# One projection tile of a hybrid encoder layer: made between the turns of the input tokens, or behind all of them

## The chip, the cores and the metric

The kernel runs on one core of one Trainium2 chip. The metric is the device time of one execution, in microseconds. The core's engines run side by side and meet only at semaphores: TensorE (PE: matrix products and transposes), VectorE (DVE), ScalarE (ACT), GpSimd (POOL), and SyncE (SP), which issues most transfers.

## The reference

A layer of a bidirectional encoder works on two groups of tokens, 2048 and 256 of width 1024, which the kernel treats as one list of 2304:

```
h = rmsnorm(x, norm1_g);  z = h @ w_in            # 1024 -> 1792 columns
y = concat[pool_mixer(z), (rg_lru fwd + bwd) * gelu(gate), conformer_conv(z)]
x = x + y @ w_out
x = x + expert_choice_ffn(rmsnorm(x, norm2_g))    # 16 experts, 1024 -> 1408 -> 1024
out = rmsnorm(x, final_g)
```

Only the first line is touched here. The Conformer part takes two groups of columns of z, `a` and `g`, forms `a * sigmoid(g)`, and convolves it over 31 neighbouring tokens, channel by channel.

## The kernel before

**Tiles.** The tokens are 18 tiles of 128 (NT = 18). For `h @ w_in` the tokens are also cut into five segments (`SEG`, NS = 5): four of 512 tokens, which is four tiles each, and one of 256. The columns of `w_in` are 14 tiles of 128. A projection tile ("z tile") is one such column tile for all 2304 tokens: per segment eight float32 products over the 1024 inputs (KD = 8), accumulated in the PSUM bank that has the segment's number. The profile shows each product as two MATMUL instructions, so a segment is 16.

**The input stage.** Each token tile passes these steps, and the engines work on neighbouring tiles at once:

- SP loads 128x1024 of x into a ring of four buffers (`n1_load`, L401); the load of tile t waits until tile t - 4 is normed.
- ACT squares and sums it (`rms`, L674) and takes the root (L675).
- DVE takes the reciprocal (L1188) and writes the normed rows, `n1_h` (L1190), into one of two buffers.
- PE turns it: eight 128x128 transposes into two PSUM banks (`turn`, L923), of the banks 4 to 7. A turn waits for the normed tile and for the evacuation of the turn two tiles back.
- ACT copies one bank (L681) and DVE the other (L1195) into `normT`, the turned tokens from which all z tiles are made.

Each engine goes through the tiles in program order. ACT does squares and root of tile t, then the copy of tile t - 1; DVE the same with its own steps. So the squares of tile t + 1 stand in ACT's queue behind its copy of tile t - 1.

**Where the first z tile is made.** PE has a loop over the four full segments. One round turns four tiles; behind the third of them, which is the turn of tile 4s + 4, the four tiles of segment s are turned and copied, and PE makes segment s of the first z tile, `G_A0` (L944). Behind the loop PE waits for the last copies, makes the fifth segment (`z_tile` with `done=NS - 1`, L969), and goes on with the z tiles G_G0, G_A1, G_G1, G_P0 and so on, all by `z_tile` at L969. These weights lie in a ring of two (`w_ring`): the first two are loaded ahead of most tokens (L396), and a further one when the tile two places back is finished (`seg_full`).

**What follows.** ACT copies each finished segment from PSUM to `rows` (`evac`, L706), G_A0 as it is, G_G0 through a sigmoid. When all ten segments of these two are out (`seg_out`), DVE multiplies them (L1252) and runs the first 31-tap convolution (L1255, L1258), and then the second. In PE's order a segment of a z tile waits for the copy of the same segment of the z tile before.

The other stages are: gates and scans of the RG-LRU, four tiles, each made in a loop round; the product with `w_out`; the choice of tokens; and the 16 experts, which fill the span from 1080 us to 2800 us.

Of the kernel before, what the change touches and what calls it, by code (L numbers as in the profile page):

```python
# [32 lines left out]
KD = D // P  # L33
# [25 lines left out]
NS = len(SEG)  # L59
# [30 lines left out]
def wait(eng, sem, value):  # L90

    if isinstance(value, int) and value <= 0:
        return
    eng.wait_ge(sem, value)
# [35 lines left out]
def encoder_layer(nc, x, consts, vecs, norm1_g, w_in, pool_w, lru_wa, lru_wx, conv_pw_w, w_out,  # L130
                  norm2_g, router_w, w_gate, w_up, w_down, final_g, y):
    ctx = ExitStack()
    with ctx:
# [46 lines left out]
        normT = lower.take("normT", [P, KD, T], F32)  # L180
        w_ring_at = lower.at
        w_ring = lower.take("w_ring", [P, 2, KD, P], F32)
# [82 lines left out]
        ps = ctx.enter_context(nc.psum_tensor("ps", [P, 8, 512], F32))  # L265
# [32 lines left out]
        n1_eva, n1_evd = sem_of("n1_eva"), sem_of("n1_evd")  # L298
        sp_ready, sp_set, bf_set = sem_of("sp_ready"), sem_of("sp_set"), sem_of("bf_set")
        rows_zeroed = sem_of("rows_zeroed")  # L300
        w_ld = [sem_of(f"w_ld{p}") for p in range(2)]
        seg_full, seg_out = sem_of("seg_full"), sem_of("seg_out")
# [612 lines left out]
        def _(pe):  # L915
            e = pe
# [9 lines left out]
            def n1_tile(t, p, k):  # L926
                e.wait_ge(n1_hr, t + 1)
                wait(e, n1_eva, t - 1)
                wait(e, n1_evd, t - 1)
                src = lambda k: n1_h[:, p, k * P:(k + 1) * P]  # L930
                turn(4 + 2 * p, src, (0, 4))
                turn(5 + 2 * p, src, (4, 8)).then_inc(n1_tr, 1)
# [3 lines left out]
            with e.Fori(0, NS - 1) as s:  # L936
                for q in range(4):
                    n1_tile(4 * s + q + 2, q % 2, 0)
                    if q == 2:
                        wait(e, n1_eva, 4 * s + 4)  # L940
                        wait(e, n1_evd, 4 * s + 4)
                        e.wait_ge(w_ld[0], 16)
                        for k in range(KD):
                            ins = e.matmul(ps[:, bass.ds(s, 1), :].rearrange("p a n -> p (a n)"),  # L944
                                           w_ring[:, 0, k, :], normT[:, k, bass.ds(512 * s, 512)],
                                           start=k == 0, stop=k == KD - 1)
                        ins.then_inc(seg_full, 1)
            e.wait_ge(n1_eva, NT)
            e.wait_ge(n1_evd, NT)

# [10 lines left out]
            def z_tile(g, n_tile, between=(), done=0):  # L961

                slot = n_tile % 2 if isinstance(n_tile, int) else n_tile[1]
                for s, (t0, c0, n) in enumerate(SEG):
                    if s < done:
                        continue
                    wait(e, seg_out, NS * (g - 1) + s + 1)
                    for k in range(KD):
                        ins = e.matmul(ps[:, s, 0:n], w_ring[:, slot, k, :], normT[:, k, t0:t0 + n],  # L969
                                       start=k == 0, stop=k == KD - 1)  # L970
                    ins.then_inc(seg_full, 1)
                    for at, work in between:
                        if at == s:
                            work()

            def z_first(g, n, between=()):
                e.wait_ge(w_ld[n % 2], 16 * (n // 2 + 1))
                z_tile(g, n, between)
# [14 lines left out]
                    e.matmul(ps[:, s, 0:n], mean_w, rows[:, (0, 3)[i], c0:c0 + n],  # L993
                             start=True, stop=True).then_inc(seg_full, 1)

            z_tile(G_A0, 0, done=NS - 1)
            for n, g in ((1, G_G0), (2, G_A1), (3, G_G1), (4, G_P0)):
                z_first(g, n)
            mean_of(0, 0, 1, 2)
            z_first(G_P1, 5, between=((2, lambda: mean_of(0, 3, 4)),))  # L1000
# [98 lines left out]
            for g in range(2):  # L1099
                ins = e.transpose(ps[:, 6, g * E:(g + 1) * E], thr_row[:, g, :], cst[0:E, C_IDENT:C_IDENT + E])  # L1100
# [575 lines left out]
```

## Time and profile before

| | us |
|---|---|
| median of 3 runs | 2844.59 (2843.25 to 2845.52) |
| the profiled execution | 2845.1 |
| its span | 2843.3 |
| PE busy in the span | 2520.5 (89%) |
| DVE busy in the span | 1738.2 (61%) |
| ACT busy in the span | 1135.3 (40%) |

The rows are read so: engine, line, operation, written tile, read tiles. A row of the timeline begins with its start and length in microseconds; instructions of one kind are merged (x16 is sixteen), and where an engine was idle before, brackets say for how long and what released it. A row of the chain of waits is a piece of the work that ended last, followed back from the end. The granted clock of PE stands in tenths or parts of full speed: 1.00 is 2.4 GHz and 0.50 is 1.2 GHz.

### The profile page before, as it was taken

The page shows a single profiled execution, that of the slowest core. Times are in us where ns is not written, and L with a number is a line of the kernel's source. Part 1 is how long each engine was busy: PE and PEld are TensorE (multiplying, and loading weights), DVE is VectorE, ACT ScalarE, POOL GpSimd, SP SyncE. Part 2 cuts the span into 40 slices and gives each one's busy share as a digit, 9 for nine tenths or more (in the row PEclk, how much of TensorE's full clock was granted, in tenths as well). Part 3 has the DMA queues.
Part 4 walks back from the last instruction along what each step waited for, and adds up shares of the span by engine and source line. Part 5 has one row for each costly group of instructions (what it writes and reads, how often), then busy time and mean ns, then how long its engine had stood idle before and what let it go on. Part 6 is the DMA issues. An engine that isn't in the chain of part 4 may idle for free.

```text
span 2843.3 us, 43270 instructions
## 1 busy us (share of the span) xinstructions
PE 2520.5 (89%) x15947; PEld 2210.3 (78%) x15947; DVE 1738.2 (61%) x2191; ACT 1135.3 (40%) x1532; POOL 584.4 (21%) x369
## 2 busy tenths in 40 slices
PE   6997689991899729999999999999999999999980
PEld 4443245551788619999999999999999999999980
DVE  5499737777233466666666666666657657657534
ACT  4100274444122204445445445445445445444433
POOL 0007312223000011213213213213213213213210
PEclk9998899995899859999999999999999999999995
DMA  5000021112544316668668668668668668668638
GB/s 169 15 22 8 0 83 32 33 39 73 166 163 148 97 46 175 159 191 209 163 191 212 159 186 214 163 187 212 164 180 219 158 181 221 163 174 222 168 80 275
DMA packets 641858, 406.74 MB, mean 143 GB/s; under 512 B 27840, under 2 KB 620992, under 8 KB 640704
## 3 DMA queue, kind: packets, MB, share of 16 engines
q1 hardware_dynamic: 614080, 366.96, 44.7%
q0 software_dynamic: 27648, 37.77, 6.9%
q8 instruction: 115, 1.88, 0.3%
q14 instruction: 15, 0.12, 0.0%
HBM read 348.04 MB, written 56.62 MB: 142 GB/s over the span
## 4 chain that ended last, share of the span: by engine, by line
PE 72%; DVE 15%; issue 5%; ACT 3%; DMA 2%; SPq 1%; POOL 0%; DVEq 0%; ACTq 0%; POOLq 0%
PE ps L1149 34%; PE ps L1166 18%; PE ps L969 9%; DVE rows L1258 7%; PE ps L1039 6%; DVE w_l L1475 2%; DVE xT L1533 1%; DMA y<-fin_y 1%; PE ps L923 1%; PE ps L1056 1%; PE ps L944 1%; PE ps L957 1%; ACT rows L794 1%; ACT w_h L862 1%; SPq L515 1%
## 5 line engine op out<-in xcount | busy, mean ns | idle before, releaser
L1149 PE MATMUL ps<-x_h,w_l 128*128 128x288 f32 x2816 | 829.9, 295 | 20.0 <-issue 20.0
L1149 PE MATMUL ps<-x_l,w_h 128*128 128x288 f32 x2816 | 828.5, 294 | 0.0
L1149 PE MATMUL ps<-x_h,w_h 128*128 128x288 f32 x2816 | 828.3, 294 | 0.0
L1475 DVE TENSOR_TENSOR w_l<-raw,w_h 128x1024 fp32r<-128x1024 f32 (+1 forms) x480 | 637.6, 1328 | 280.6 <-ACT w_h L862 280.0
L862 ACT ACTIVATE w_h<-raw 128x1024 fp32r<-128x1024 f32 (+1 forms) x480 | 546.1, 1144 | 501.4 <-PE ps L1166 303.2
L1149 PEld LDWEIGHTS ps<-x_h,w_l 128*128 128x128 f32 x2816 | 528.9, 188 | 20.1 <-issue 20.1
L1149 PEld LDWEIGHTS ps<-x_l,w_h 128*128 128x128 f32 x2816 | 529.1, 188 | 0.0
L1149 PEld LDWEIGHTS ps<-x_h,w_h 128*128 128x128 f32 x2816 | 529.0, 188 | 0.0
L652 POOL DMA_INDIRECT resid<-y_rows,idx_cur x144 | 250.8, 1742 | 975.6 <-ACT y_rows L877 940.2
L1166 PE MATMUL ps<-h_h,w_l 128*128 128x288 f32 x1408 | 415.4, 295 | 6.7 <-DVE h_l L1550 6.7
L1166 PE MATMUL ps<-h_h,w_h 128*128 128x288 f32 x1408 | 413.9, 294 | 0.0
L1166 PE MATMUL ps<-h_l,w_h 128*128 128x288 f32 x1408 | 413.8, 294 | 0.0
L969 PE MATMUL ps<-normT,w_ring 128*128 128x512 f32 (+1 forms) x1056 | 409.0, 549 | 1.9 <-ACT rows L794 1.0
L969 PEld LDWEIGHTS ps<-normT,w_ring 128*128 128x128 f32 x1056 | 201.3, 191 | 208.6 <-issue 200.1
L637 POOL DMA_INDIRECT gathered<-tokens,idx_next x144 | 153.1, 1063 | 642.1 <-issue 440.5
L1166 PEld LDWEIGHTS ps<-h_h,w_l 128*128 128x128 f32 x1408 | 264.1, 188 | 10.2 <-DVE h_l L1550 10.2
L1166 PEld LDWEIGHTS ps<-h_l,w_h 128*128 128x128 f32 x1408 | 264.2, 188 | 0.0
L1166 PEld LDWEIGHTS ps<-h_h,w_h 128*128 128x128 f32 x1408 | 264.1, 188 | 0.0
L1258 DVE SCALAR_TENSOR_TENSOR rows<-rows,vec 128x2320 f32<-128x2320 f32 x60 | 204.8, 3413 | 2.1
L888 ACT ACTIVATE sig<-ps 128x288 f32<-128x288 f32 x176 | 72.4, 411 | 291.0 <-PE ps L1149 290.9
L1039 PE MATMUL ps<-wo_h,mix_l 128*128 128x512 f32 x288 | 118.6, 412 | 66.5 <-DVE mix_l L1365 66.5
L1573 DVE STREAM_TRANSPOSE y_rows<-ps 128x288 f32<-128x288 f32 x128 | 61.9, 483 | 173.4 <-PE ps L1166 172.3
(213 smaller groups left out, 2474.2 us busy)
## 6 DMA issues: line engine op xcount, KB each, us to landing
raw<-w_gate SPq DMA_DIRECT2D x176, 512.0 KB, 4.2
raw<-w_up SPq DMA_DIRECT2D x176, 512.0 KB, 4.1
raw<-w_down SPq DMA_DIRECT2D x128, 704.0 KB, 5.5
n_x<-x SPq DMA_DIRECT2D x18, 512.0 KB, 4.1
mix_in<-mixed SPq DMA_DIRECT2D x18, 512.0 KB, 4.5
s_x<-x SPq DMA_DIRECT2D x18, 512.0 KB, 5.3
resid<-s_r SPq DMA_DIRECT2D x18, 512.0 KB, 3.3
tokens<-s_h SPq DMA_DIRECT2D x18, 512.0 KB, 5.0
```

The lines of the kernel that those rows point to most:

```text
L515: e.dma_start(router[BLK * r:BLK * r + BLK, 2 * q + h, :], router_w[at:at + BLK, :]).then_inc(gain_b_ld, 16)
L637: e.indirect_dma_start(gathered[:, c, :], None, token_parts, bass.IndirectOffsetOnAxis(ap=idx_next[:, c:c + 1], axis=0)).then_inc(x_got[c ...
L652: e.indirect_dma_start(resid_parts, bass.IndirectOffsetOnAxis(ap=idx_cur[:, c:c + 1], axis=0), y_rows[:, c, :], None, compute_op=ALU.add). ...
L862: e.activation(w_h[:, m % SPLIT, 0:k * P], raw[:, m % RAW, 0:k * P], ACT.Copy).then_inc(hi_done, 1)
L888: e.activation(sig[:, j % 2, :], ps[:, 2 * (j % 2), 0:SLOTS], ACT.Sigmoid).then_inc(sig_done, 1)
L969: ins = e.matmul(ps[:, s, 0:n], w_ring[:, slot, k, :], normT[:, k, t0:t0 + n], start=k == 0, stop=k == KD - 1)
L1039: ins = e.matmul(ps[:, 2 * p + h, :], lhs[:, p, k, :], rhs[:, k, cols], start=n == 1, stop=n == 3 * KD)
L1149: ins = e.matmul(ps[:, bank, 0:SLOTS], lhs(k), rhs[:, k, 0:SLOTS], start=m == 1, stop=m == 3 * KD)
L1166: ins = e.matmul(ps[:, bank, 0:SLOTS], lhs(k), rhs[:, k, 0:SLOTS], start=m == 1, stop=m == 3 * KF)
L1258: ins = e.scalar_tensor_tensor(out=rows[:, c, mid], in0=rows[:, v, LO - 15 + k:HI - 15 + k], scalar=tap(k), in1=rows[:, c, mid], op0=ALU.m ...
L1475: e.tensor_tensor(w_l[:, m % SPLIT, 0:k * P], raw[:, m % RAW, 0:k * P], w_h[:, m % SPLIT, 0:k * P].bitcast(F32), ALU.subtract).then_inc(lo ...
L1573: e.transpose(y_rows[:, :, BLK * dd:BLK * dd + BLK], ps[:, 2 + dd % 2, 0:SLOTS].rearrange("p (c n) -> p c n", n=BLK)).then_inc(rel, 1)
```

## The change

The four full segments of G_A0 leave the loop over the turns. G_A0 is made whole by `z_first`, with all five segments, behind the last turn and the last copies, as the next four z tiles are. `z_first` also holds the wait for the weights. Products, order of sums and banks stay the same.

```
             with e.Fori(0, NS - 1) as s:
                 for q in range(4):
                     n1_tile(4 * s + q + 2, q % 2, 0)
-                    if q == 2:
-                        wait(e, n1_eva, 4 * s + 4)
-                        wait(e, n1_evd, 4 * s + 4)
-                        e.wait_ge(w_ld[0], 16)
-                        for k in range(KD):
-                            ins = e.matmul(ps[:, bass.ds(s, 1), :].rearrange("p a n -> p (a n)"),
-                                           w_ring[:, 0, k, :], normT[:, k, bass.ds(512 * s, 512)],
-                                           start=k == 0, stop=k == KD - 1)
-                        ins.then_inc(seg_full, 1)
             e.wait_ge(n1_eva, NT)
             e.wait_ge(n1_evd, NT)
...
-            z_tile(G_A0, 0, done=NS - 1)
-            for n, g in ((1, G_G0), (2, G_A1), (3, G_G1), (4, G_P0)):
+            for n, g in ((0, G_A0), (1, G_G0), (2, G_A1), (3, G_G1), (4, G_P0)):
                 z_first(g, n)
```

## Rows read from the trace of the kernel before

**Rows 1.** The page, the chain that ended last: shares by engine, by line.
```profile
PE 72%; DVE 15%; issue 5%; ACT 3%; DMA 2%; SPq 1%; POOL 0%; DVEq 0%; ACTq 0%; POOLq 0%
PE ps L1149 34%; PE ps L1166 18%; PE ps L969 9%; DVE rows L1258 7%; PE ps L1039 6%; DVE w_l L1475 2%; DVE xT L1533 1%; DMA y<-fin_y 1%; PE ps L923 1%; PE ps L1056 1%; PE ps L944 1%; PE ps L957 1%; ACT rows L794 1%; ACT w_h L862 1%; SPq L515 1%
```

**Rows 2.** The chain in order of time, 79 to 700 us: start, length, what.
```profile
79.14 34.62 PE ps L969 x96
```

**Rows 3.** DVE's timeline, 83 to 125 us.
```profile
114.21 2.58 DVE L1252 TENSOR_TENSOR rows<-rows 128x2320 f32<-128x2320 f32 x1 [30.26 <-ACT rows L706]
```

**Rows 4.** PE's timeline, 0 to 82 us.
```profile
20.19 1.97 PE L923 MATMUL ps<-cst,n_h 128*128 128x128 f32 x8 [0.22 <-DVE n_h L1190]
21.95 7.95 PE L944 MATMUL ps<-normT,w_ring 128*128 x16
29.74 1.91 PE L923 MATMUL ps<-cst,n_h 128*128 128x128 f32 x16
34.62 3.38 PE L923 MATMUL ps<-cst,n_h 128*128 128x128 f32 x16 [2.97 <-DVE n_h L1190]
37.83 7.03 PE L944 MATMUL ps<-normT,w_ring 128*128 x16
44.70 1.91 PE L923 MATMUL ps<-cst,n_h 128*128 128x128 f32 x16
49.58 1.07 PE L923 MATMUL ps<-cst,n_h 128*128 128x128 f32 x8 [2.96 <-DVE n_h L1190]
51.38 1.97 PE L923 MATMUL ps<-cst,n_h 128*128 128x128 f32 x8 [0.74 <-DVE n_h L1190]
53.14 7.72 PE L944 MATMUL ps<-normT,w_ring 128*128 x16
60.70 1.91 PE L923 MATMUL ps<-cst,n_h 128*128 128x128 f32 x16
65.57 3.78 PE L923 MATMUL ps<-cst,n_h 128*128 128x128 f32 x16 [2.96 <-DVE n_h L1190]
69.14 8.25 PE L944 MATMUL ps<-normT,w_ring 128*128 x16
77.23 1.04 PE L923 MATMUL ps<-cst,n_h 128*128 128x128 f32 x8
79.14 3.04 PE L969 MATMUL ps<-normT,w_ring 128*128 128x256 f32 x13 [0.88 <-DVE normT L1195]
```

**Rows 5.** DVE's timeline, 0 to 90 us.
```profile
10.88 1.28 DVE L1190 SCALAR_TENSOR_TENSOR n_h<-n_x,rstd,gain_a 128x1024 f32<-128x1024 f32 x1
22.08 0.16 DVE L1188 RECIPROCAL rstd<-sdev 128x1 f32<-128x1 f32 x1 [1.25 <-ACT sdev L675]
22.28 1.28 DVE L1190 SCALAR_TENSOR_TENSOR n_h<-n_x,rstd,gain_a 128x1024 f32<-128x1024 f32 x1
48.05 1.28 DVE L1190 SCALAR_TENSOR_TENSOR n_h<-n_x,rstd,gain_a 128x1024 f32<-128x1024 f32 x1
52.94 1.28 DVE L1190 SCALAR_TENSOR_TENSOR n_h<-n_x,rstd,gain_a 128x1024 f32<-128x1024 f32 x1
78.30 0.69 DVE L1195 COPY normT<-ps 128x512 f32<-128x512 f32 x1 [6.61 <-PE ps L923]
```

**Rows 6.** ACT's timeline, 0 to 82 us.
```profile
22.86 1.05 ACT L674 ACTIVATE n_sq<-n_x 128x1024 f32<-128x1024 f32 x1
```

**Rows 7.** The input loads, 18 of 512 KB: time from issue to landing.
```profile
DMA to landing us min/median/max: 3.5/4.1/8.6
```

**Rows 8.** Stretches of 1 us: busy PE, PEld, DVE, ACT, POOL; granted clock; DMA share; GB/s.
```profile
20.00:21.00 1.00, 0.81 (x4) 0.81 (x5) 0.82 (x2) 0.82 (x2) 0.00 (x0) 1.00 0.82 320
34.00:35.00 1.00, 0.38 (x2) 0.41 (x3) 1.00 (x3) 0.67 (x3) 0.00 (x0) 0.52 0.00 0
37.00:38.00 1.00, 1.00 (x8) 1.00 (x7) 0.40 (x1) 1.00 (x2) 0.00 (x0) 0.77 0.76 229
71.00:72.00 1.00, 1.00 (x3) 0.38 (x2) 0.70 (x2) 0.00 (x0) 0.00 (x0) 0.71 0.00 0
```

## The prediction

> **What bounds the kernel now.** I read the page's chain of waits first. PE holds 72% of it, most in the experts' products (L1149, L1166), far behind this change. The turns (L923) and the segments made between them (L944) hold 1% each [rows 1]. So the whole question is how many microseconds the input stage passes on to what follows.
>
> The chain by time shows how. From 79.14 us on it is one piece of PE, 34.62 us of L969 without a gap: the fifth segment of G_A0 and all of G_G0 [rows 2]. DVE's timeline shows what waits behind: DVE is idle for 30.26 us until ACT has brought out the last segment of G_G0, and starts the convolutions at 114.21 [rows 3]. Nothing is buffered there, so a shift of the time at which PE begins G_A0's fifth segment, 79.14 us now, should shift DVE's start and the chain behind it by as much. I look for that one time in the changed kernel.
>
> Then PE's timeline of the input stage. Four blocks of L944 stand in it, at 21.95, 37.83, 53.14 and 69.14; behind each, turns that had queued up run at once, and then PE waits some 3 us for DVE's normed tile [rows 4]. While a block runs, the other engines come to rest, but not at once: a part of the next tiles' norming is done under it. That is the cover that the change gives up.
>
> **Removed: the four blocks.** Each lasts from its start to the next turn: 29.74 - 21.95 = 7.79, 44.70 - 37.83 = 6.87, 60.70 - 53.14 = 7.56, 77.23 - 69.14 = 8.09 [rows 4]. The sum is 30.3 us. They go from the middle of the stage.
>
> **Added: four segments at its end.** At full clock 34.62 us hold one half segment and four and a half, five in all [rows 2], so 6.92 us each; four cost 27.7 us. Nothing on the chain can run beside them: all tokens are turned by then, DVE has only small constants to compute, and its convolution needs G_G0, which is behind them in PE's queue. PE comes to them from turns with pauses, so it may start at the low clock. The first block now took 7.79 instead of 6.92, the third 7.56, the fourth 8.09 and the second 6.87 [rows 4]: a loss of 0 to 1.2 us. The windows show the fourth at granted 0.5 until about 71.6, and the clock back at 37.5 before the second [rows 8]. The lower end is 0. For the upper end I take the longest stretch of work that stayed slow, from 65.57 to 71.6, 6.0 us; wholly in segments it would lose 3.0. I take 1.0, near the first and fourth block. Together 28.7 us.
>
> **Moved closer: the turns.** With no block between them, the pace of the stage is that of its loop. The norming of tile t + 1 waits in ACT's queue behind the copy of tile t - 1, which waits for that turn. So a loop of two tiles runs: copy, squares (1.05) [rows 6], root, reciprocal (0.16), norming (1.28) [rows 5], turn, copy. Before the first block the trace shows it undisturbed. The normed tiles 1 and 5 begin at 10.88 and 22.28 [rows 5]: 11.40 us for two rounds, 5.70 each; the even tiles beside them give 5.75 and I take 5.73 as the slow round. In these rounds a turn of eight takes 1.97 us, while behind a block sixteen take 1.91 [rows 4]: the turns of the slow rounds run at the low level of the clock, although the window at 20 us records 1.00 [rows 8]. I hold the durations against that entry. With a fast turn (the one of 1.07 at 49.58 [rows 4]) the round from tile 11 to tile 13 took 52.94 - 48.05 = 4.89 us [rows 5]. These are the two ends.
>
> Which one applies depends on the clock. Five turns from 8.79 to 22 us left it slow. But two slow turns close together, 3.38 us from 34.62 on, brought it up at 37.5 [rows 4, 8], two others of 3.78 us from 65.57 on did not, and a pause of 2.97 us had taken it down at 34.0. So without blocks I expect it to go up and down; I put a third of the rounds at the fast end, nearer to the slow one, because the undisturbed stretch was all slow. That is 5.73 - 0.84 / 3 = 5.45 us.
>
> From tile 5 to tile 17 are six rounds: 22.28 + 6 x 5.45 = 55.0 is the start of the last norming. It lasts 1.28, and the last turn, slow, 1.97. Behind the turn come the last copy and the waits, 0.87 from the end of the last turn (78.27) to 79.14 [rows 4, 5]. PE begins G_A0 at 59.1 us. Six slow rounds give 60.8, six fast ones 55.7 (54.8 with a fast last turn too).
>
> **Transfers and other queues.** No instruction of SP, ACT, DVE or POOL changes, but the loads are asked for faster, at 512 KB per 2.8 us. The load of tile t is issued at the end of norming t - 4; four tiles take 11.5 us, of which the last 3.0 lie between the start of t's squares and the end of its norming. So a landing within 8.5 us is hidden; the median is 4.1 and the worst 8.6, among the first loads with all constants and weights beside them [rows 7]. I put nothing for it; with all landings at 8.6, four tiles would take 12.0, and the stage 1.6 us more. ACT's copies of G_A0, and the tables ACT loads there, get earlier relative to PE and need no cover. The weights were loaded long before; the next load of them waits for the whole of G_A0, as now, and has all of G_G0's 31 us to land.
>
> **Sum.** 59.1 + 28.7 = 87.8 us for the time at which the fifth segment begins, against 79.14: 8.7 us later. Put otherwise, the turns' part shrinks by 20.0 and 28.7 are added. On the profiled execution's own time, 2845.1, that is 2853.8; the median of the runs is 0.5 below that execution, so 2853.3.
>
> **A rule about the clock.** The rows above show slow turns over the first 13 us, at a PE that is busy two thirds of the time. The Trainium skill ("TensorE: Matmul & The Clock Gate", What's actually happening) says that the throttled state is the default and that activity releases it. Read strictly, the denser turns of the new stage would release it for good. The trace agrees only in part, as a pause of 2.97 us took it back. This is the first rival.
>
> **Rivals.**
>
> *The clock stays up through the turns.* For it: the rise at 37.5 from two turns alone. Against: the first 13 us, and pauses of over 1 us in every round, longer still when turns are fast. PE begins at 54.8 and loses nothing in the first segment: 54.8 + 27.7 = 82.5, 3.4 us later: 2848.0.
>
> *The clock stays low through the turns, and for the longest stretch of the first segments* or the loads are late (1.6). 60.8 + 27.7 + 1 to 3 = 89.5 to 91.5, or 91.1 with late loads: 10.4 to 12.4 us later, 2855.0 to 2857.0. For it: all undisturbed rounds are slow. Against: the rise at 37.5.
>
> *Not slower: the stage falls back on DVE's own pace.* If the loop of two tiles isn't what holds it once PE is free, and ACT and DVE overlap fully, a tile costs DVE 0.16 + 1.28 + 0.69 = 2.13 us at most [rows 5]. Twelve tiles are 25.6, so PE begins at 22.28 + 25.6 + 1.28 + 1.0 + 0.87 = 51.0, and 51.0 + 27.7 = 78.7, 0.4 us earlier than 79.14: 2844.2, no change. It decides from a pace of 2.1 us a tile. Against it: ACT's order, and DVE idle 1.25 us for the root in each round [rows 5].
>
> *The shift isn't passed on whole.* The clock also goes up and down behind the stage; a shift by 9 us meets it at other moments, worth about one lost or won start of 1 us each way, at several places: up to 3 us to either side.
>
> **Chances.** The forecast, with PE's start of the fifth segment 7 to 10 us later, 0.56; clock up, 0.16; clock low or late loads, 0.20; DVE's pace, 0.04; something outside these 0.04. For the range I take 2848 from the first rival, and 2857.5, the end of the second with little added. About 0.2% (5.7 us) is what a measurement of this kernel can tell from no change. The first rival is within it, and so is DVE's pace; with the near edge of the forecast (some 0.02) that makes 0.22 for the same. Faster by over 0.2% gets 0.03, from what is outside, and slower 0.75.
>
> **What would show it.** In the changed profile: L944 is gone; the normed tiles keep rounds of 4.9 to 5.7 us with turns of eight in both sizes; G_A0's first matmul at L969 at 57 to 61 us; its fifth segment at 86 to 90; DVE's first product at about 123 instead of 114.21, and everything behind with the same offset. I am wrong if turns follow each other at 2.1 us or less, if ACT waits for input loads past tile 1, or if DVE's start is later by 9 us and the end is not.

## The result, and the profile after

| | before | after |
|---|---|---|
| median, us | 2844.51 (2842.28 to 2846.18, 8 runs) | 2852.72 (2849.65 to 2854.98, 8 runs) |
| the profiled execution | 2845.1 | 2851.91 |
| its span | 2843.3 | 2850.1 |

The changed kernel is slower, by 8.2 us between the medians: the ratio is 1.0029, with a 95% interval from 1.0019 to 1.0039, which is 5.4 to 11.1 us. The forecast was 8.7 us later on the profiled execution and a time of 2853.3.

The line numbers move by about ten behind the change: a z tile is now L960 (L969 before), the norming L1180 (L1190), DVE's first product L1242 (L1252). This is PE's timeline of the input stage (start, length, what, and in brackets the idle time before with its releaser), to be read against [rows 4]:

```profile
12.55 1.97 PE L923 MATMUL ps<-cst,n_h 128*128 128x128 f32 x8 [1.36 <-DVE n_h L1180]
15.05 1.54 PE L923 MATMUL ps<-cst,n_h 128*128 128x128 f32 x8 [0.53 <-DVE n_h L1180]
18.36 1.06 PE L923 MATMUL ps<-cst,n_h 128*128 128x128 f32 x8 [1.76 <-DVE n_h L1180]
20.25 1.97 PE L923 MATMUL ps<-cst,n_h 128*128 128x128 f32 x8 [0.83 <-DVE n_h L1180]
...
54.65 1.97 PE L923 MATMUL ps<-cst,n_h 128*128 128x128 f32 x8 [1.05 <-DVE n_h L1180]
57.24 1.97 PE L923 MATMUL ps<-cst,n_h 128*128 128x128 f32 x8 [0.63 <-DVE n_h L1180]
60.05 70.39 PE L960 MATMUL ps<-normT,w_ring 128*128 128x512 f32 x175 [0.83 <-ACT normT L681]
```

The queued pairs of turns are gone. From 20.25 us on every turn of eight takes 1.94 to 1.97 us, with a pause of 0.6 to 1.3 us before it. PE begins G_A0 at 60.05, with all five of its segments still to make. DVE's timeline has the two normings that bound the six rounds (tiles 5 and 17), and the first product, which stood at 114.21 [rows 3]:

```profile
21.72 1.28 DVE L1180 SCALAR_TENSOR_TENSOR n_h<-n_x,rstd,gain_a 128x1024 f32<-128x1024 f32 x1
55.90 1.28 DVE L1180 SCALAR_TENSOR_TENSOR n_h<-n_x,rstd,gain_a 128x1024 f32<-128x1024 f32 x1
...
124.45 2.58 DVE L1242 TENSOR_TENSOR rows<-rows 128x2320 f32<-128x2320 f32 x1 [59.56 <-ACT rows L706]
```

(55.90 - 21.72) / 6 = 5.70 us a round. Wide stretches of the same profile show the clock (columns as in [rows 8]: busy PE, PEld, DVE, ACT, POOL, then granted clock, DMA share, GB/s):

```profile
20.00:40.00 20.00, 13.70 (x56) 10.98 (x56) 14.51 (x23) 12.73 (x29) 0.00 (x0) 0.50 0.65 197
40.00:60.00 20.00, 13.69 (x56) 10.98 (x56) 13.67 (x23) 12.02 (x27) 0.28 (x3) 0.50 0.37 109
60.00:64.00 4.00, 3.96 (x5) 1.81 (x6) 2.47 (x17) 1.53 (x3) 0.00 (x0) 0.52 0.01 2
64.00:70.00 6.00, 6.00 (x15) 2.66 (x14) 0.76 (x6) 0.60 (x1) 0.00 (x0) 1.00 0.01 3
```

PE is busy 68% of the time. From 20 us on it is at 1.2 GHz (0.50) through all the turns and the first 3.8 us of G_A0 (the clock is back at 63.8; the mean of 60 to 64 is 0.52). The chain by time then has nine full segments' worth of PE in one piece, four more than the piece of [rows 2]:

```profile
60.05 63.97 PE ps L960 x160
```

DVE's first product is 10.2 us later, but the span is only 6.8 us longer. The other 3.4 us came back later in this one execution; what the profiles tell of them stands with the second profiles below.

### The profile page after: what moved, and what is told of

Read it like the earlier page. It is cut to its first block, busy times and chain, and to the rows that moved or that the text cites. A ratio compares the mean times of both kernels' runs of the same rounds, so it can differ in the third digit from the quotient of the medians.

```text
span 2850.1 us, 43234 instructions
## 1 busy us (share of the span) xinstructions
PE 2527.1 (89%) x15947; PEld 2214.5 (78%) x15947; DVE 1736.8 (61%) x2191; ACT 1135.7 (40%) x1532; POOL 584.4 (21%) x369
## 4 chain that ended last, share of the span: by engine, by line
PE 72%; DVE 15%; issue 5%; ACT 4%; DMA 2%; SPq 1%; POOL 0%; DVEq 0%; ACTq 0%; POOLq 0%
PE ps L1139 34%; PE ps L1156 18%; PE ps L960 10%; DVE rows L1248 7%; PE ps L1029 6%; DVE w_l L1465 2%; DVE xT L1523 1%; PE ps L923 1%; DMA y<-fin_y 1%; PE ps L1046 1%; ACT rows L794 1%; PE ps L948 1%; ACT w_h L862 1%; SPq L515 1%; DVE sig L1546 0%
## 5 line engine op out<-in xcount | busy, mean ns | idle before, releaser
L960 PE MATMUL ps<-normT,w_ring 128*128 128x512 f32 (+1 forms) x1120 | 437.7, 553 | 1.8 <-ACT rows L794 1.0
L960 PEld LDWEIGHTS ps<-normT,w_ring 128*128 128x128 f32 x1120 | 214.0, 191 | 224.4 <-issue 215.9
```

## The experiments

Each kernel was timed beside the kernel before on the same chip, whose medians there were 2844.1 to 2844.5. Differences from the kernel before are taken against those; differences from the changed kernel are between medians of two measurements.

**Half of the change.** Segments 0 and 1 stay in the loop.

```
-            with e.Fori(0, NS - 1) as s:
+            with e.Fori(0, 2) as s:
                 for q in range(4):
                     n1_tile(4 * s + q + 2, q % 2, 0)
                     if q == 2:
                         ...
+            with e.Fori(0, 2) as s:
+                for q in range(4):
+                    n1_tile(4 * s + q + 10, q % 2, 0)
-            z_tile(G_A0, 0, done=NS - 1)
+            z_tile(G_A0, 0, done=2)
```

> Segments 0 and 1 of G_A0 stay between the turns, 2 and 3 are made behind the last copies. My theory: each segment that leaves the turns shortens them by what was not hidden (some 4.8 us) and adds 6.9 us behind them, so half the move costs about half: PE begins G_A0's third segment at about 68 to 70 us, DVE's first product comes about 5 us later than in the kernel before (119 us), and the median is 3 to 5 us above before. Rival, that the cost is one of the clock at the end of the turns and not of the segments: two segments moved cost nearly as much as four, 8 us. Rival, that the moved segments have no cover to lose: nothing, 0 us.

Measured: 2847.49 (11 runs) against 2844.45, ratio 1.0012 (1.0003 to 1.0021), so 3.0 us. PE's and DVE's timelines:

```profile
68.51 46.99 PE L972 MATMUL ps<-normT,w_ring 128*128 128x512 f32 x112 [0.88 <-DVE normT L1198]
...
119.41 2.58 DVE L1255 TENSOR_TENSOR rows<-rows 128x2320 f32<-128x2320 f32 x1 [46.10 <-ACT rows L706]
```

DVE's product is 5.2 us later, half of 10.2. The cost goes by the segment, and both rivals, 8 us and 0 us, fall: the interval is 0.9 to 6.0 us.

**A pure delay.** The kernel before with two useless segments between the last copies and the fifth one.

```
+            for again in range(2):
+                for k in range(KD):
+                    e.matmul(ps[:, 7, :], w_ring[:, 0, k, :], normT[:, k, 1536:2048],
+                             start=k == 0, stop=k == KD - 1)
             z_tile(G_A0, 0, done=NS - 1)
```

> The kernel before with two more segments of eight products (made of the tokens of segment 3 and read by nobody) between the last copies and G_A0's fifth segment: a pure delay of PE by 13.8 us at full clock. If a shift of that point is handed on whole, the median is 13.8 us above before. If later stages take part of it back as a fixed share, as the 3.5 us of 10.3 in the profiles would be read, about 9 us. If they take back or add a few us by where the clock's changes happen to meet the work, 13.8 with 2 to 3 us either way, and the offset of DVE's instructions changes in few steps at places where the granted clock differs.

Measured: 2857.04 (5 runs), ratio 1.0047 (1.0033 to 1.006), so 12.6 us of the 13.8. DVE's first product:

```profile
128.04 2.58 DVE L1256 TENSOR_TENSOR rows<-rows 128x2320 f32<-128x2320 f32 x1 [43.98 <-ACT rows L706]
```

That is 13.8 us after 114.21. The interval is 9.4 to 17.1 us. A fixed share taken back would have given 9 us, just outside it; the median has the delay handed on, but for 1.2 us.

**PE kept busy between the turns.** The changed kernel with products of constants behind each turn.

```
                 turn(5 + 2 * p, src, (4, 8)).then_inc(n1_tr, 1)
+                for k in range(4):
+                    e.matmul(ps[:, 0, 0:P], ident, cst[:, C_ONES:C_ONES + P], start=True, stop=True)
```

> The changed kernel with four 128x128 products behind each turn (identity by a block of ones, into bank 0, read by nobody), so that PE has hardly a pause between turns. If the low clock of the turns is part of the cost, the clock goes up within the first turns, turns of eight take 1.07 us instead of 1.97, a round of two tiles 4.9 us instead of 5.7, PE begins G_A0 at 55 to 56 us instead of 60.05 and loses nothing in its first segment: 5 to 6.5 us faster than the changed kernel, 2 to 3 above before. If the clock does not matter there, the rounds stay at 5.7 us or get longer by the added products, and the time stays 8 us above before or more.

Measured: 2846.06 (11 runs), ratio 1.0005 (0.9996 to 1.0014), which is 6.7 us below the changed kernel's median. PE's timeline (the added products are L934), one wide stretch, and the chain:

```profile
12.31 1.97 PE L923 MATMUL ps<-cst,n_h 128*128 128x128 f32 x8
14.07 1.38 PE L934 MATMUL ps<-cst 128*128 128x128 f32 x8
15.29 1.04 PE L923 MATMUL ps<-cst,n_h 128*128 128x128 f32 x8
...
51.70 1.09 PE L923 MATMUL ps<-cst,n_h 128*128 128x128 f32 x8 [0.52 <-DVE n_h L1182]
```
```profile
36.00:53.00 17.00, 13.87 (x115) 12.63 (x114) 14.20 (x21) 11.70 (x26) 0.14 (x2) 1.00 0.48 150
```
```profile
53.69 62.03 PE ps L962 x160
```

Adding work made it faster. From 8.81 to 17 us PE runs without a pause, and the clock goes up during the added products at 14.07: the turn at 15.29 takes 1.04 us. It stays up, though PE still pauses by up to 0.9 us between the turns. The six rounds are 4.8 us on average, PE begins G_A0 at 53.7 instead of 60.05, and the 160 matmuls take 62.03 instead of 63.97 us. So the low clock costs the changed kernel 6.4 us in the turns and 1.9 in the first segment. Without that, it would be no slower than this measurement can tell (the interval is -1.1 to 4.0 us).

Two things differ at once here: the pauses are shorter, and what fills them are products and not turns. Which of them keeps the clock up, no run separates. That products are not needed to bring it up is shown below, by pairs of turns.

**The opposite: finer pieces between the turns.**

```
-            with e.Fori(0, NS - 1) as s:
+            for q in range(2):
+                n1_tile(q + 2, q % 2, 0)
+            with e.Fori(0, NS - 2) as s:
                 for q in range(4):
-                    n1_tile(4 * s + q + 2, q % 2, 0)
+                    n1_tile(4 * s + q + 4, q % 2, 0)
+                    if q == 0:
+                        wait(e, n1_eva, 4 * s + 4)
+                        ...
+                    part(s, 2 * q, 2 * q + 2)
...
-            for n, g in ((0, G_A0), (1, G_G0), (2, G_A1), (3, G_G1), (4, G_P0)):
+            z_tile(G_A0, 0, done=NS - 1)
+            for n, g in ((1, G_G0), (2, G_A1), (3, G_G1), (4, G_P0)):
```

The edit is shown against the changed kernel. `part(s, k0, k1)` makes the products k0 to k1 - 1 of segment s. The last two turns follow behind the loop in the same way, with two products each, and behind them the last four products of segment 3 in one piece.

> The opposite of the change: the same eight products of each full segment, but two behind each of four turns instead of eight behind one. If the cover is what counts, PE works without long pauses at full clock, a tile costs it 1.0 us of turn and 1.73 of products, so a round of two tiles 5.5 us with the segments inside, PE begins the fifth segment at 60 to 64 us instead of 79.14, DVE's first product comes at 95 to 99 us, and the kernel is 15 to 19 us faster than before. If ACT and DVE wait for PE as long as they do behind a whole segment, the time stays where it is before, within 3 us.

Measured: 2826.07 (4 runs), ratio 0.9936 (0.9921 to 0.9951): 18.4 us faster than before. PE's timeline and a wide stretch:

```profile
41.19 1.04 PE L923 MATMUL ps<-cst,n_h 128*128 128x128 f32 x8
42.06 1.88 PE L938 MATMUL ps<-normT,w_ring 128*128 x4
43.78 1.04 PE L923 MATMUL ps<-cst,n_h 128*128 128x128 f32 x8
...
62.77 52.56 PE L982 MATMUL ps<-normT,w_ring 128*128 128x256 f32 x138
```
```profile
27.00:57.00 30.00, 30.00 (x139) 18.17 (x138) 23.07 (x34) 20.68 (x45) 0.00 (x0) 1.00 0.49 155
```

A tile takes 43.78 - 41.19 = 2.59 us with its share of a segment inside, less than the 2.85 that the changed kernel takes for the turn alone. PE has no pause and the full clock; the norming is wholly under it. Two things make up the gain. From 20 us to the fifth segment the kernel before needs 58.95 us, of which PE is idle for 10.5 [rows 4, the brackets]; this one needs 42.74 with no idle time. The other 5.7 us are the same turns and products at a clock that is low for less of the time.

**ACT's copy one tile later.** The changed kernel, but the squares of a tile no longer stand behind the turn two tiles back: ACT copies tile t - 2, and not t - 1, behind the squares of tile t.

```
-                if not (isinstance(t, int) and t == 0):
-                    n1_evac(t - 1, 1 - p)
+                if not (isinstance(t, int) and t < 2):
+                    n1_evac(t - 2, p)
             ring_tiles(e, n1_tile, step, 4)
+            n1_evac(NT - 2, 0)
             n1_evac(NT - 1, 1)
```

> The changed kernel, but ACT does squares and root of tile t and then the copy of tile t - 2 instead of t - 1, so that the norming of a tile no longer stands behind a turn in ACT's queue. If the loop of two tiles through ACT's order sets the pace of the turns, as I worked it out, the pace falls from 2.85 us a tile to what DVE needs, 2.0 to 2.2, PE begins G_A0 at 48 to 52 us instead of 60.05 and its fifth segment at 76 to 80, as in the kernel before: the median is within 3 us of before. That is the rival that I gave 4% for the changed kernel as it is. If the input loads set the pace (512 KB in 2.1 us is more than they were asked for so far), ACT waits for DMA past tile 1 and PE begins at 55 us or later. If the order does not matter, nothing changes: 8 us above before.

Measured: 2841.06 (11 runs) against 2844.14, ratio 0.9989 (0.9979 to 0.9998). PE begins G_A0 at 49.38, and two stretches and the waits for input loads (total us, times, longest) are:

```profile
19.85 3.62 PE L924 MATMUL ps<-cst,n_h 128*128 128x128 f32 x16 [2.06 <-DVE n_h L1181]
24.39 1.06 PE L924 MATMUL ps<-cst,n_h 128*128 128x128 f32 x8 [0.92 <-DVE n_h L1181]
...
49.38 35.88 PE L961 MATMUL ps<-normT,w_ring 128*128 128x512 f32 x91 [0.83 <-ACT normT L681]
```
```profile
20.00:35.00 15.00, 11.04 (x57) 9.07 (x58) 14.03 (x22) 13.41 (x30) 0.00 (x0) 0.73 0.74 224
35.00:49.00 14.00, 9.85 (x56) 7.85 (x56) 12.65 (x20) 10.74 (x23) 0.28 (x3) 0.82 0.58 167
```
```profile
ACT n_sq L674 <- DMA n_x<-x: 7.0, 4, 2.8
```

The order of ACT's work did set the pace. Without it DVE is busy 92% of these 29 us. At DVE's pace, and with the clock between its levels, DVE's first product comes at 111.91, 2.3 us ahead of the kernel before, and the median is 3.1 us ahead. The loads begin to show: four waits for them, 7.0 us in all, where the changed kernel has two, both at the start, of 4.9 us.

The clock goes up and down here in a PE that does nothing but turns, busy 74% and 70% of the time, little more than the 68% of the changed kernel. In the rows shown two turns run unbroken for 3.62 us, at first slow, and the next turn takes 1.06.

**Spread pieces, ACT's copy later, and with or without an early clock.** The two edits together, and in a second kernel also four products of constants behind each of the first four turns.

> The spread products and ACT's copies one tile later, without the added products of constants. If the early clock is what the last version won over the spread one (PE at the low level up to 26 us), this one is at 2826, as the spread version. If ACT's order is, it is at 2823, and if the two share it, at 2824 to 2825, with PE's fifth segment at 61 to 62 us instead of 62.77 and 60.08.

> Products spread two behind each turn, ACT's copies one tile later, and four products of constants behind each of the first four turns to bring the clock up. If PE is the bound of the spread version, at 2.6 us a tile from 21.8 us on, ACT's order brings only an earlier start of that stretch (2 to 3 us), and the early clock another 2 to 3 us that the spread version lost between 20 and 27 us at the low clock: 22 to 24 us faster than before. If the rest of the spread version's time lies in the waits of ACT's order, more, up to 28. If neither, as the spread version, 18.

Measured: 2826.21 without the added products (5 runs, ratio 0.9938, 0.9925 to 0.9952) and 2823.06 with them (5 runs, ratio 0.9926, 0.9913 to 0.994). The same turn and piece at 20 us, first without and then with them:

```profile
20.34 1.94 PE L924 MATMUL ps<-cst,n_h 128*128 128x128 f32 x8 [2.45 <-DVE n_h L1204]
22.08 3.62 PE L939 MATMUL ps<-normT,w_ring 128*128 x4
```
```profile
20.32 1.06 PE L924 MATMUL ps<-cst,n_h 128*128 128x128 f32 x8 [1.31 <-DVE n_h L1209]
21.22 1.88 PE L943 MATMUL ps<-normT,w_ring 128*128 x4
...
60.08 25.50 PE L988 MATMUL ps<-normT,w_ring 128*128 128x256 f32 x67
```

Once PE is the bound, ACT's order brings nothing (2826.21 against 2826.07); the 3 us are the early clock's. PE begins the fifth segment at 63.1 us without the added products and at 60.1 with them. The version with the added products is 21.1 us faster than before and 29.7 faster than the changed kernel.

**Both kernels again, for second profiles.** Each is one execution.

> The kernel before once more, for a second profile. If the 1.8 to 2.4 us that the changed kernel and the three experiments win against the first profile at 757 us, at the product with w_out, are a matter of where the clock's change falls, this profile shows it at another moment and a step of 1 us or more between two profiles of the same kernel. If the first profile is typical, both agree within 0.5 us, and the gain belongs to the kernels.

> The changed kernel once more, for a second profile. If the turns are held at the low clock by their own pauses, as in its first profile (0.50 from 20 to 63.6 us), the second has rounds of 5.7 us and PE begins G_A0 at 59.5 to 61 us again. If it is a matter of chance, some turns take 1.07 us and it begins 1 us or more earlier.

Measured: the kernel before 2842.98, with a span of 2841.2 and DVE's first product at 113.97; the changed kernel 2855.3, with a span of 2853.5 and this:

```profile
60.64 64.65 PE ps L960 x160
125.73 2.58 DVE rows L1242
```
```profile
20.00:40.00 20.00, 13.72 (x57) 10.98 (x56) 14.24 (x22) 12.85 (x28) 0.00 (x0) 1.00 0.60 185
```

The turns are slow again, now throughout (1.94 to 1.97 us), though this record gives the clock as 1.00: the durations are the witness, as in [rows 8]. In this pair DVE's first product is 11.8 us later and the span 12.3 us longer, where the first pair had 10.2 and 6.8. At the start of the product with `w_out`, the first profile of before and that of the changed kernel show:

```profile
740.00:750.00 10.00, 6.83 (x33) 5.78 (x32) 4.55 (x7) 2.89 (x5) 0.00 (x0) 0.87 0.52 178
750.00:760.00 10.00, 10.00 (x40) 8.07 (x39) 2.61 (x3) 1.66 (x2) 0.00 (x0) 0.79 0.43 148
```
```profile
750.00:760.00 10.00, 7.87 (x37) 6.41 (x36) 4.55 (x7) 2.90 (x5) 0.00 (x0) 0.84 0.73 222
760.00:770.00 10.00, 10.00 (x50) 8.36 (x49) 2.42 (x3) 1.66 (x2) 0.00 (x0) 0.99 0.29 105
```

Counting as lost the share by which the clock is under 1.00, times the 10 us of a window, before loses 1.3 + 2.1 us there, the first execution of the changed kernel 1.6 + 0.1, which is 1.7 us less. DVE's additions behind this product (`s_r`) show the same: they are 8.7 us later than in the kernel before at 745 us and 7.0 us later from 763 us on. That is half of the 3.4 us. Of the other half, 0.8 us are gone by 505 us, and the rest comes and goes up to the end.

The second profile of before has the same low stretch as the first (0.84 and 0.82 in the same two windows), so my guess that it would move was wrong. It is 0.7 to 0.9 us ahead of the first from 430 us on and 2.1 us at the end, the last step within the last output tiles; I did not find the cause. The second profile of the changed kernel has the long low stretch too, while all seven experiments have the short one. So two executions of one kernel can differ there, but with two profiles of the kernel before it stays open whether the 1.7 us are luck, or whether the other kernels meet the short stretch more often.

## Why the prediction was right or wrong

Its time was 0.6 us off, and that is luck: two errors stand against each other in it. The fifth segment began later than forecast, and part of the delay was made up behind the stage. The forecast had its start 7 to 10 us later, with a chance of 0.56; it began 10.4 us later in the first profile and 11.7 in the second.

*Where the question lies: right.* A shift of the fifth segment goes to DVE's first product and on to the end. Eight kernels bear it out (the offsets are those of one profile each, of two for the changed kernel):

| kernel | DVE's first product against 114.21 | median against before |
|---|---|---|
| changed | +10.2 and +11.5 | +8.2 |
| half | +5.2 | +3.0 |
| delay | +13.8 | +12.6 |
| filled | +2.0 | +1.6 |
| ACT later | -2.3 | -3.1 |
| spread | -16.5 | -18.4 |
| spread, ACT later | -16.1 | -17.9 |
| spread, ACT later, early clock | -19.1 | -21.1 |

From the last row to the delay, 32.9 us on DVE are 33.7 in the median: it is handed on whole. All medians lie below the offsets, by 0.4 to 3.3 us. The reference of 114.21 doesn't explain it (the second profile of before has 113.97, which would widen the gap), so it arises behind DVE's first product. The 1.7 us at the product with `w_out`, which all experiments have, are of that size; more is not shown.

*Removed and added segments: right, but for the clock's share.* Four segments at full clock cost 27.6 us (4 x 62.03 / 9); the forecast had 27.7. The loss to the clock in the first was 1.9, in the second profile 2.6, where I had taken 1.0 of a range of 0 to 3.0.

*The pace of the turns: the loop right, its clock wrong.* The slow round measured 5.70 against 5.73, and the order of ACT that I blamed is shown to be its cause. But a third of the rounds was to run at the fast end, and none of the six from tile 5 on did; only one early turn, at 18.36, was fast in one profile. Two slow turns side by side had raised the clock in the kernel before. There DVE's two normings came close together:

```profile
33.09 1.28 DVE L1190 SCALAR_TENSOR_TENSOR n_h<-n_x,rstd,gain_a 128x1024 f32<-128x1024 f32 x1
35.08 1.28 DVE L1190 SCALAR_TENSOR_TENSOR n_h<-n_x,rstd,gain_a 128x1024 f32<-128x1024 f32 x1
```

They are 2.0 us apart, because the two turns before them had queued up behind the block and run at once (29.74, x16), so that ACT went through two tiles without waiting for a turn. The next two turns then ran unbroken for 3.4 us. In the six rounds of the changed kernel the turns begin 2.6 to 3.2 us apart, and each has a pause on both sides. I took a row from a situation that the change removes. That put PE's start at 59.1 instead of 60.05 (60.64), and the fifth segment at 87.8 instead of 60.05 + 27.6 + 1.9 = 89.5. What happened is the second rival, the clock that stays low (10.4 us later in its first form, to which I gave 0.20 together with late loads).

*What lies behind: undersized.* I put the meeting of the shift and the clock behind the stage at up to 3 us either way and at zero in the sum. It gave back 3.4 us in the first pair and took 0.5 in the second; the medians differ by 2.0 us less than DVE's offset in the first pair and 3.6 less than in the second. This hides the first error.

*Transfers: right.* ACT waited for them only for tiles 0 and 1. At a pace near 2.1 us a tile instead of 2.85 they begin to count, as the run with ACT's copy later shows. My price for late loads was too high by its own terms: a landing of 8.6 and the 3.0 us behind it make 11.6 us for four tiles and not 12.0. That price stands in the second rival, not in the sum.

*The rivals.* The rule of the Trainium skill ("TensorE: Matmul & The Clock Gate", What's actually happening), that activity releases the throttle, is borne out by the filled kernel, and not by the changed one: its turns keep PE 68% busy in both 20 us stretches and leave the clock at 0.50. DVE's pace, at 4%, did not come by itself, but its price was right: with ACT's order removed PE begins at 49.38, where I had worked out 51.0, and the kernel is not slower than before.

## What to carry to other kernels

When one engine alternates between feeding others and its own long work, try neither a long block between the feeds nor the block at the end, but a block cut so that each piece fits the others' time for one tile. Here eight products in one piece give 2844 us, behind everything 2853, and in four pieces 2826; no other size was run. Before moving work out of PE's pauses, ask what the pauses then do to its clock, and take the price of a turn from a stretch in which it stands as it will stand.

## What the runs showed of the hardware that was not expected

- A PE at 68% with pauses of 0.6 to 1.3 us stayed at 1.2 GHz for 44 us; with useless products in the pauses (82% busy, pauses of up to 0.9 us) it stayed at 2.4 GHz for 38 us, and the kernel was 6.7 us faster for them.
- Turns alone, with PE busy 70 to 74%, had the clock going up and down (0.73 and 0.82 on average) where some of them ran in pairs without a pause.
- The granted clock in a profile can say 1.00 in its first stretch, in one of them over all the turns, while the same turn takes 1.97 us and not 1.07.
- Two executions of the same kernel differ by 2.1 us (before) and 3.4 us (changed) in span, the latter half of the 6.8 us that the first pair shows. One pair of profiles is not enough for a change of 0.3%.
